# Host lays inputs and outputs out in the order of the partitions: a hybrid streaming trunk without its turning products

### What is the reference?

```python
def run_trunk(x, lp, g_final, past):
    h = x
    mix, st = token_mixers(rmsnorm(h, lp['g_mix']), lp, past)
    h = h + mix
    h = h + hier_moe(rmsnorm(h, lp['g_ffn']), ...)   # top-1 of 4 groups, top-2 of its 8 experts
    return rmsnorm(h, g_final), st

def token_mixers(u, lp, past):
    q, k, v, xb, gb, zc, xbc, dtr = split(u @ lp['w_in'])
    o_a = stick_breaking(q, [k_past, k], [v_past, v])    # 8 heads of 64
    o_b, lru_conv1, lru_h1 = rglru_branch(xb, gb, ...)   # width 512, causal conv of 4
    o_c, ssm_conv1, ssm_h1 = ssd_branch(zc, xbc, dtr, ...)  # 8 heads of 64, state 128
    gates = sigmoid(u @ lp['w_gate'] + lp['b_gate'])
    merged = sum of gates[i] * (o_i @ its rows of w_branch_out)
    return merged @ lp['w_out'], (k, v, lru_conv1, lru_h1, ssm_conv1, ssm_h1)
```

### What was edited?

The host lays out the arrays so that each DMA finds one contiguous run per partition, and takes apart what leaves in that layout. Tokens come with the width on the partitions. Their sum of squares is a product with a matrix of ones, which gives it on every partition: for the first two tiles eight products each, for the others VectorE sums first and one product follows. Past keys, states and parameters need no product any more, and keys, tails and states are stored as they lie. The units of weights, the values' weights and the two blocks of gate weights keep their bytes in the slots (the gate blocks come with their zeros). The first tile's value item takes its passes in another order.

```diff
     for t, (o0, n) in enumerate(TT):
-        src = a["x_prompt"][0, o0:o0 + n, :] if t < NT - 1 else a["x_sample"][0]
-        sp.dma_start(x0[0:n, t, :], src).then_inc(x_in[t], 16)
+        sp.dma_start(xT0[t].rearrange("p k n -> p (k n)"), a["x_cols"][:, KD * o0:KD * (o0 + n)]
+                     ).then_inc(x_in[t], 16)
         if t == 1:
             for c in range(2):
-                sp.dma_start(v_raw[:, 4 * c:4 * c + 4, :],
-                             a["w_in"][0, 512 * c:512 * (c + 1), 1024:1536].rearrange("(k p) n -> p k n", p=P)
-                             ).then_inc(unit_in[3 * c], 16)
+                sp.dma_start(ring[:, 2048 * c:2048 * (c + 1)], a["v_tiles"][c]).then_inc(unit_in[3 * c], 16)
...
-                    sp.dma_start(kp_raw, a["cache_sb_k"][0, 0].rearrange("(b p) h d -> p b (h d)", p=P)
+                    sp.dma_start(kpT.rearrange("p c t -> p (c t)"), a["past_k_cols"]).then_inc(S["kp_in"], 16)
...
-                sp.dma_start(dst, src.rearrange("(k p) n -> p k n", p=P)).then_inc(unit_in[SLOT[u]], 16)
+                sp.dma_start(dst, a["unit_tiles"][u - 1]).then_inc(unit_in[SLOT[u]], 16)
...
-            def x_turn(t):
+            def x_mean(t):   # TensorE
                 n = TT[t][1]
-                z = zz[t % 2]
+                out = zz[t % 2][:, 0, 0:n]
+                if t >= 2:
+                    pe.wait_ge(S["sqs_r"], t - 1)
+                    pe.wait_ge(S["std_r"], t - 1)
+                    pe.matmul(out, ones, sq_sum[t % 2][:, 0:n], start=True, stop=True).then_inc(S["xs_ps"], 1)
+                    return
...
                 for k in range(KD):
-                    m = pe.transpose(z[:, k // 4, (k % 4) * P:(k % 4) * P + n], x0[0:n, t, k * P:(k + 1) * P],
-                                     ident[0:n, 0:n])
-                m.then_inc(S["xt_ps"], 1)
+                    m = pe.matmul(out, ones, x_sq[t][:, k * P:(k + 1) * P], start=k == 0, stop=k == KD - 1)
+                m.then_inc(S["xs_ps"], 1)
...
+                elif kind == "v" and hh == 0:
+                    uh, ur = (x[:, :, 0:P] for x in (u_high_r, u_rest_r))
+                    for k in range(KD):
+                        if k % 2 == 0:
+                            pe.wait_ge(S["high_r"], k // 2 + 1)
+                        pe.matmul(bank, uh[:, k, :], v_high[:, k, :], start=k == 0, stop=False)
+                    pe.wait_ge(S["ut_r"], 1)
+                    for k in range(KD):
+                        pe.matmul(bank, ur[:, k, :], v_high[:, k, :], start=False, stop=False)
+                    for k in range(KD):
+                        if k % 2 == 0:
+                            j = k // 2
+                            pe.wait_ge(*((S["rest_r"], j + 1) if j < NVD else (S["v_rest_p"], j - NVD + 1)))
+                        m = pe.matmul(bank, uh[:, k, :], v_rest[:, k, :], start=False, stop=k == KD - 1)
...
-            def past_keys(i):        # 16 products, with their copies on VectorE
-            def keys_out(t):         # 20 products, with their copies on ScalarE
-            def state_in(_):         # 4 products
-            def tails_turn(_):       # 1 product
-            def state_out(i):        # 8 products
-            def params(_):           # 2 products, and gain_turn 1
...
+            def x_square(t):   # ScalarE
+                act.wait_ge(x_in[t], 16)
...
+                act.activation(x_sq[t % 2][:, 0:KD * n], xT0[t].rearrange("p k n -> p (k n)"), ACT.Square
+                               ).then_inc(S["sq_r"], 1)
+            def x_mean(t):     # ScalarE
+                act.wait_ge(S["xs_ps"], t + 1)
...
+                act.activation(rstd_b[t % 2][:, 0:n], zz[t % 2][:, 0, 0:n], ACT.Sqrt, scale=1.0 / D, bias=eps
+                               ).then_inc(S["std_r"], 1)
...
+            def x_square(t):   # VectorE
...
+                dve.tensor_tensor(u_rest[:, :, o0:o0 + n], xT0[t], bc(gains_mix.unsqueeze(2), P, KD, n), ALU.mult
+                                  ).then_inc(S["xg_r"], 1)
+                if t >= 2:
...
+                    dve.tensor_reduce(sq_sum[t % 2][:, 0:n],
+                                      x_sq[t % 2][:, 0:KD * n].rearrange("p (k n) -> p n k", k=KD), AXX, ALU.add
+                                      ).then_inc(S["sqs_r"], 1)
+            def x_mean(t):     # VectorE
...
+                link(dve.reciprocal(r, r))
+                v = u_rest[:, :, o0:o0 + n]
+                dve.tensor_tensor(v, v, bc(r.unsqueeze(1), P, KD, n), ALU.mult).then_inc(S["ut_u"], 1)
...
+    t["x_cols"] = np.concatenate([x[lo:lo + n].reshape(n, KD, P).transpose(2, 1, 0).reshape(P, -1)
+                                  for lo, n in TT], axis=1)
...
+    t["unit_tiles"] = np.stack([unit_columns(w, u) for u in UNITS[1:]])
```

More of the change, by code:

```diff
@@ L208 @@
 for _t in range(2, NT):
-    job(_t - 1, "x_turn", _t)
+    job(_t - 1, "x_mean", _t)
     job(_t - 1, "u_split", _t)
     if _t + 1 < NT:
-        job(_t - 1, "x_norm", _t + 1)
+        job(_t - 1, "x_square", _t + 1)
 job(NT, "params", 0)
[L214 to L217, removed]
+job(IDX[("q", 0, 0)] + 2, "keys_out", 0)
 job(MIX0 + 1, "dt_turn", 0)
@@ L364, in trunk_and_experts @@
         high_r = [ring_r[:, 2 * s + 1] for s in range(NSLOT)]
+        slot_flat = [ring[:, 2048 * s:2048 * s + 1024] for s in range(NSLOT)]
         v_raw = ring[:, 0:4096].rearrange("p (k n) -> p k n", k=KD)
@@ L407, in trunk_and_experts @@
         z2 = at(z2_off, NT, W)
-        x0 = at(xc_off, NT, D)
+        x_flat = region("x_flat", xc_off, NT * D, F32)
+        xT0 = [x_flat[:, D * t:D * t + KD * n].rearrange("p (k n) -> p k n", k=KD) for t, (_, n) in enumerate(TT)]
         tmp = cut[0]
@@ L416, in trunk_and_experts @@
             raw.append(first[:, 2048 * s:2048 * s + 1024].rearrange("p (k n) -> p k n", k=KD))
+            slot_flat.append(first[:, 2048 * s:2048 * s + 1024])
             rest_r.append(first_r[:, 2 * s])
@@ L431, in trunk_and_experts @@
         vp_sb = at(merged_off + NT * W, KB, W)
[L432 to L436, removed]
+        norm = region("norm", xconv_off, 2 * D + 4 * P, F32)
+        x_sq = [norm[:, D * i:D * (i + 1)] for i in range(2)]
+        sq_sum = [norm[:, 2 * D + P * i:2 * D + P * (i + 1)] for i in range(2)]
+        rstd_b = [norm[:, 2 * D + P * i:2 * D + P * (i + 1)] for i in range(2, 4)]
         dtT = at(z2_off + 1536, T)
@@ L625, in trunk_and_experts @@
         wg_in = [sem(f"wg_in{s}") for s in range(2)]
-        ko_out = [sem(f"ko_out{s}") for s in range(2)]
         u2_out = [sem(f"u2_out{s}") for s in range(2)]
@@ L702, in _ @@
                     reload_x(0)
[L703 to L709, removed]
-                sp.dma_start(dst, src.rearrange("(k p) n -> p k n", p=P)).then_inc(unit_in[SLOT[u]], 16)
+                dst = slot_flat[SLOT[u]]
+                if unit[0] == "branch" and unit[1] == 0:
+                    dst = at(ring_off + 2048 * SLOT[u], 1024)
+                sp.dma_start(dst, a["unit_tiles"][u - 1]).then_inc(unit_in[SLOT[u]], 16)
             last_out = SLOT[OUTU + 3]
@@ L797, in _ @@
                 sp.wait_ge(S["fin_r"], 2 * t + 2)
-                dst = o["y_p"][0, o0:o0 + n, :] if t < NT - 1 else o["y_s"][0]
+                dst = o["y_p"][o0:o0 + n, :] if t < NT - 1 else o["y_s"]
                 sp.dma_start(dst, h[0:n, t, :]).then_inc(S["fin_out"], 16)
             sp.wait_ge(S["fin_out"], 16 * NT)
-            for name, n in (("v_out", 2), ("tl_out", 6), ("so_out", 2)):
+            for name, n in (("v_out", 2), ("tl_out", 1), ("so_out", 2), ("k_out", 1)):
                 sp.wait_ge(S[name], 16 * n)
             for s in range(2):
-                sp.wait_ge(ko_out[s], 16 * ((NT + 1 - s) // 2))
                 sp.wait_ge(u2_out[s], 16 * ((NT + 1 - s) // 2))
@@ L1034, in att_values @@
                 m.then_inc(S["o_r"], 1)
-            def state_in(_):
[L1037 to L1041, removed]
             def ssm_turn(t):
@@ L1122, in ssd_turn @@
                 m.then_inc(S["yt_ps"], 1)
-            def tails_turn(_):
-                pe.wait_ge(S["lru_h"], 2 * WT)
-                pe.wait_ge(S["turn_r"], 2 * NT)
-                pe.transpose(oa[0:TAILS, 0:P], tails, ident).then_inc(S["tl"], 1)
-            def state_out(i):
-                pe.wait_ge(S["h_r"], NT - 1 + i)
-                state = [hT, hS][i]
-                for j in range(WT):
-                    m = pe.transpose(ms[:, j * P:(j + 1) * P], state[:, j * P:(j + 1) * P], ident)
-                m.then_inc(S["so_ps"], 1)
             def ffn_turn(t):
@@ L1329, in over_tables @@
                 m.then_inc(S["route_ps"], 1)
-            steps = {f.__name__: f for f in (past_keys, keys_out, dt_turn, att_scores, att_after, att_values,
-                                             state_in, ssm_turn, lru, ssd_decay, ssd_mix, ssd_turn, tails_turn,
-                                             state_out, ffn_turn, logits, ranks, table, weights, params, x_turn)}
-            pe.wait_ge(S["consts"], 1)
```

(178 more changed lines are left out.)

188 lines of the change are left out of this document (50 added, 138 removed).

### What did one profiled run look like?

One profiled execution on the slowest core, in us unless ns is written; L12 is line 12 of the kernel. 1 busy time (PEld: TensorE's weight loads), 2 busy tenths in 40 slices (PEclk: granted clock), 3 DMA queues, 4 the chain that ended last, 5 costly groups with the idle time before them and its releaser, 6 DMA issues.

```text
span 1184.5 us, 16742 instructions
## 1 busy us (share of the span) xinstructions
PE 1110.0 (94%) x6636; PEld 783.2 (66%) x6636; DVE 531.9 (45%) x995; ACT 331.7 (28%) x561; POOL 224.7 (19%) x242
## 2 busy tenths in 40 slices
PE   5999999999999999999999679999999989998996
PEld 4899878789988899999999633344334333333342
DVE  4332878763356645534335732333333333332344
ACT  4324434443466444344331201111111111111113
POOL 6000432324413365522210000000000000000000
PEclk9999999999999999999999779999999999999998
DMA  9469553463312122253282579999999999999982
GB/s 191 113 101 114 58 54 45 48 52 37 111 43 68 55 58 85 63 152 90 72 318 100 210 284 430 382 428 429 426 429 427 426 429 427 429 426 428 429 340 82
DMA packets 93868, 263.16 MB, mean 222 GB/s; under 512 B 5084, under 2 KB 73912, under 8 KB 81384
## 3 DMA queue, kind: packets, MB, share of 16 engines
q1 hardware_dynamic: 87216, 250.36, 61.8%
q0 software_dynamic: 3456, 6.58, 1.7%
q10 hardware_dynamic: 3128, 5.29, 1.2%
HBM read 258.24 MB, written 7.64 MB: 224 GB/s over the span
## 4 chain that ended last, share of the span: by engine, by line
PE 65%; DMA 25%; DVE 5%; issue 2%; ACT 2%; SPq 0%; POOL 0%; DVEq 0%; ACTq 0%; POOLq 0%
DMA arena<-in_w_expert_up 20%; PE za L1232 13%; PE pj L836 11%; PE pj L837 11%; PE pj L838 11%; DMA ring<-in_w_in 3%; PE zb L1247 3%; PE pj L870 2%; PE pj L842 1%; PE pj L843 1%; PE ms L1155 1%; DVE arena L2027 1%; PE zb L991 1%; PE zb L1103 1%; PE oa L1020 1%
## 5 line engine op out<-in xcount | busy, mean ns | idle before, releaser
L1232 PE MATMUL za<-arena 128*64 128x512 f32 x1024 | 234.0, 611 | 22.5 <-DMA arena<-in_w_expert_up 20.6
L836 PE MATMUL pj<-u_high_r,ring_r 128*128 128x288 f32 x736 | 224.1, 305 | 0.1
L837 PE MATMUL pj<-u_rest_r,ring_r 128*128 128x288 f32 x736 | 216.8, 294 | 0.0
L838 PE MATMUL pj<-u_high_r,ring_r 128*128 128x288 f32 x736 | 216.7, 294 | 0.0
L1232 PEld LDWEIGHTS za<-arena 128*64 128x64 f32 x1024 | 73.8, 140 | 173.7 <-issue 141.3
L836 PEld LDWEIGHTS pj<-u_high_r,ring_r 128*128 128x128 f32 x736 | 138.2, 188 | 13.4 <-issue 11.6
L837 PEld LDWEIGHTS pj<-u_rest_r,ring_r 128*128 128x128 f32 x736 | 138.3, 188 | 0.6
L838 PEld LDWEIGHTS pj<-u_high_r,ring_r 128*128 128x128 f32 x736 | 138.1, 188 | 0.0
L1857 DVE TENSOR_TENSOR ring_r<-ring,ring_r 128x1024 fp32r<-128x1024 f32 x62 | 78.3, 1267 | 101.1 <-ACT ring_r L1405 101.0
L1247 PE MATMUL zb<-arena 128*64 128x512 f32 x512 | 113.6, 595 | 3.8 <-DVE arena L2366 1.3
L1247 PEld LDWEIGHTS zb<-arena 128*64 128x64 f32 x512 | 36.2, 137 | 74.2 <-issue 71.4
(11 more groups left out here) (487 smaller groups left out, 2027.5 us busy)
## 6 DMA issues: line engine op xcount, KB each, us to landing
arena<-in_w_expert_gate SPq DMA_DIRECT2D x32, 2048.0 KB, 26.5
arena<-in_w_expert_down SPq DMA_DIRECT2D x32, 2048.0 KB, 17.2
arena<-in_w_expert_up SPq DMA_DIRECT2D x29, 2048.0 KB, 18.2
ring<-in_w_in SPq DMA_DIRECT2D x26, 512.0 KB, 8.5
ring<-in_w_gate SPq DMA_DIRECT2D x24, 512.0 KB, 3.8
arena<-in_x_prompt SPq DMA_DIRECT2D x8, 512.0 KB, 4.5
ring<-in_w_branch_out SPq DMA_DIRECT2D x8, 512.0 KB, 3.4
arena<-in_w_expert_up SPq DMA_DIRECT2D x4, 1024.0 KB, 16.7
```

The source lines that it names most:

```text
L836: pe.matmul(out, left[0], right[0], start=k == 0, stop=False)
L837: pe.matmul(out, left[0], right[1], start=False, stop=False)
L838: return pe.matmul(out, left[1], right[0], start=False, stop=k == last - 1)
L1232: m = pe.matmul(za[j * BLK:(j + 1) * BLK, b, :], xT[spare][:, k, j * BLK:(j + 1) * BLK], w[:, j * KD + k, :], start=k == 0, stop=k == KD - 1)
```

### How fast was the old version?

| | us |
|---|---|
| median of three runs (lowest to highest) | 1182.77 (1181.59 to 1183.57) |
| span of the profiled execution | 1184.5 |
| TensorE busy with matmuls | 1110.0 (94%) |
| VectorE busy | 531.9 (45%) |
| ScalarE busy | 331.7 (28%) |
| mean DMA rate over the span | 222 GB/s |

### What was expected?

The prediction took TensorE's start and product count to bound the front, and the experts' weight stream at 425 GB/s the last part. 1182.8 less 8.5 less 8 is 1166.3 us, stated as 1167 us, range 1160 to 1174 us.

### Did it help?

The kernel now needs 0.71% less time.

The changed kernel takes 1174.82 us, the median of five runs (1171.33 to 1176.11), as against 1182.77 us before: 8 us faster, a ratio of 0.9929 with a 95% interval of 0.9910 to 0.9948. Run again beside the experiments it had 0.9942 (0.9923 to 0.9960), so the gain is 6 to 8 us. The span of the profiled execution is 1169.5 us; it was the quickest of the five. The trace before, with its span of 1184.5 us, is therefore of an execution some 4 us slower than the median. So the two traces lie 15.0 us apart where the medians lie 8 us apart, and not every difference between them is the change's.

The account below looks back on a forecast made before the run.

Parts of the forecast that it names:

- TensorE without gaps in the front, and the experts' stream moving with the front: Front part: TensorE nearly gapless once begun; whatever is saved there moves the experts' weight stream forward about one for one.
- The first product of the values begins 8 to 10 us earlier, counted as 8.5 us: Start: quicker loads put TensorE's first value product at 12 to 14 us instead of 22.07 us; 8.5 us counted.
- VectorE's second multiplication and sum fit beside 5 to 6 us of value products per tile: Value products: VectorE's added work per tile should fit beside TensorE's 5 to 6 us per tile.
- Some 73 products at 0.11 us are 8 us: Front part, TensorE: about 92 turning products go, 19 replace them; some 73 fewer at 0.11 us, about 8 us.
- The microsecond taken off for the new chain: First value items: a microsecond may be lost while the tiles' new chain feeds them, so 1167 instead of 1166.3 us.
- the strongest other way: Start: longer VectorE and ScalarE chain, loads no faster, starves first value items and adds a wait; 1187 us, slower 0.02.
- term of the start: Start of TensorE's value products: 8 to 10 us gained by quicker loads, 8.5 us counted.

### Why was the prediction wrong?

The prediction said faster, 1167 us with a range of 1160 to 1174 us, from two gains of about the same size: 8.5 us at the start, by loads in long runs, and 8 us by some 73 fewer products. The kernel took 1174.8 us. The main cause of the gain, as far as runs show it, is the products that are gone: with 36 of them put back, and nothing else, the changed kernel lost 4.0 us of its 6 to 8 us, and from the last value product to the first attention scores it needs 55.5 us where the kernel before needs 60.9 us. The miss comes from the start: the loads gained 4.0 us there, half of what was counted, and the new chain of the tokens lost them again. What makes up the rest of the gain stays open; a stop at the kernel's end, told below, is one candidate.

- **TensorE without gaps in the front, and the experts' stream moving with the front.** Right behind the values: from there to the attention TensorE is busy for 55.00 of 55.00 us (51 to 106 us; before, 59.56 of 60), so products cost what they take. The stream follows: from the first product of the experts to the last group of eight it is 469.1 us before, and 467.7 and 470.5 us in two traces of the changed kernel. During the values TensorE does wait, in both kernels.

- **The first product of the values begins 8 to 10 us earlier, counted as 8.5 us.** This step failed first in its reading of the profile. It took the row at 22.07 us on the chain for the beginning; it is a resumption, behind the load that landed at 18.5 us and the splits that followed. The timeline of the kernel before shows both:

```profile
15.09 0.79 PE L836 MATMUL pj<-ring_r,u_high_r 128*128 128x512 f32 x1 [4.28 <-DVE u_rest_r L1845]
...
22.07 0.50 PE L836 MATMUL pj<-ring_r,u_high_r 128*128 128x512 f32 x1 [2.12 <-POOL ring_r L2527]
```

  The changed kernel begins at 13.36 us, inside the 12 to 14 us that were forecast, but that is 1.7 us earlier and not 8.5 us. The item ends at about 22.1 us, where it ended at about 26.6 us, so 4.5 us were to be had. With the loads alone laid out in long runs the values ended 4.0 us earlier than before, which is the size of the term by itself.

- **VectorE's second multiplication and sum fit beside 5 to 6 us of value products per tile.** This overlap failed, and it cost the rest. TensorE takes its work in order, and the mean of each later tile stands in front of the value item of the tile before it. The mean waits for VectorE's sum (1.86 us for a whole tile), which comes last in a loop of reciprocal, scaling, ScalarE's rounding, subtraction and gains. From the mean of the third tile to that of the fourth the loop takes 8.8 us (25.32 to 34.13 us), and the mean with the products of one tile about 7 us, part of them at the low clock. TensorE stood for 3.3, 1.5 and 1.4 us, 6.2 us together, and the last value product started at 50.8 us, where it was 50.5 us before. With eight products with ones instead of VectorE's sum at these tiles, all three waits were gone, the last value product started at 47.3 us and the kernel was 6.0 us faster.

- **GpSimd's part in it.** The second tile's scaling and subtraction took 2.43 and 2.20 us, where the same operations take 1.23 us at the later tiles; GpSimd's two subtractions ran from 15.28 to 21.26 us, and took 3.0 us each. In the trace before they took 2.3 us each and VectorE was slowed there too (2.68 us for a scaling of 0.75 us). The Trainium skill, GPSIMD Engine Reference, section 1, states that GpSimd shares its interfaces to SBUF, the memory on the core, with VectorE and contends with those of its instructions that run in a 2-port perf mode or have two inputs there. The trace agrees, with 2.43 us as against 1.23 us for the same two-input operation. No run took this away, so its share of the first wait of 3.3 us stays open.

- **Some 73 products at 0.11 us are 8 us.** The price was right: 36 of them are worth 4.0 us, 0.11 us each. Of the 5.4 us gained between the values and the scores, 4.0 us are those 36; two products of the parameters and gaps of 0.4 us make up part of the rest, and some 0.8 us of it stays open. But 21 of the 73 are those of the later tiles, and they went into the start, where waits took their place. There the price was also wrong for what was added: a product with ones is two matmuls in the trace (eight take 1.95 us, 0.24 us each), and TensorE's count falls by 54 and not by 73 (6636 to 6582). The 13 of the states and tails come to 1.4 us by that price; the traces after the scores differ by more than that from one execution to the next (from the scores to the first expert 578.2 and 581.6 us in two traces of the changed kernel, 581.9 us before), so it is not shown.

- **The microsecond taken off for the new chain, and the strongest other way.** The prediction named this very chain as the way to a slower kernel, and gave it one microsecond in the sum. It took the whole term of the start and more: the last value product starts 0.3 us later than before in one trace of the changed kernel and 2.9 us later in another, although the loads alone brought it forward by 4.0 us.

- **The end of the kernel, which the prediction left alone.** After the last expert products TensorE stops for 4.25 us in the trace before, and waits there for nothing that the profile shows ("issue"). The changed kernel does not stop:

```profile
1162.39 1.94 PE L1247 MATMUL zb<-arena 128*64 128x512 f32 x8
1168.58 2.82 PE L1179 MATMUL pj<-arena,low 128*128 128x512 f32 x4 [4.25 <-issue]
```

```profile
1152.19 1.94 PE L1187 MATMUL zb<-arena 128*64 128x512 f32 x8
1154.06 1.98 PE L1119 MATMUL pj<-arena,low 128*128 128x512 f32 x4
```

  From that last group to the end it takes 22.1 us before, 18.7 us with the loads alone laid out in long runs (a stop of 2.20 us), and 17.3 to 17.4 us in all four traces of the changed kernel and its variants. Of the difference between the traces before and after, 4.8 us lie here, about as much as the products are worth. The trace before is of an execution some 4 us above the median, so how much of this is in the medians, and whether it is the change's doing, is not shown.

### What carries over to other kernels?

Read the beginning of an engine's work from its timeline, not from the chain: a row of the chain can be a resumption after a wait. Before work is moved from one engine to another to save a few products, lay out the loop for one tile over all engines, in the order of their queues, and compare it with the time the busy engine needs for the tile; here eight products, together 1.95 us, on the busiest engine were cheaper than a sum of 1.86 us on an engine that is busy for only 46% of the kernel (though for 8.8 of 10 us just there), since TensorE had to wait for that sum. Products that lie in a stretch without gaps are worth their time: 36 of them at 0.11 us were 4.0 us. And look at which execution a trace shows: here the two traces differ by nearly twice what the medians do.

### What was not expected of the hardware?

- What short runs cost depended on the tensor. Units of 512 KB in runs of 512 bytes landed after 8.5 us (median) from `w_in`, whose rows are 16,416 bytes long, and after 3.8 us from `w_gate`, whose rows are 12,288 bytes long; in runs of 4 KB the units that go into the ring, of all tensors together, take 3.3 us. Between 80 and 130 us, with units of `w_in`, the same 88 GB/s took a DMA share of 0.82 before and of 0.26 after; between 450 and 560 us, with units of `w_gate` and `w_branch_out` above all, 96 GB/s took 0.33 and 99 GB/s took 0.29. The Trainium skill, DMA: Bandwidth & Descriptors, in its specifications gives 512 bytes as the least transfer for line rate. The units of `w_gate` nearly agree with that, those of `w_in` do not, and there the measurement decides. Whether the rows' length is the cause was not tried.
- Short stops of TensorE cost more than themselves. After it had stood for 3.3 us, the granted clock between 25 and 35 us was 0.84 in one trace of the changed kernel and 0.75 in another, and the same value product took 0.43 us from start to start instead of 0.23 us. In the second trace the clock fell again after the third stop (0.89 between 35 and 50 us), and the values ended 2.6 us later. With the sums as products, and no stop, it was 1.00 in both stretches. Two levels stand behind these means, 1.2 and 2.4 GHz: in the first trace the granted clock was 0.51 between 25.8 and 28.2 us and 1.00 between 28.4 and 32 us. The Trainium skill, TensorE: Matmul & The Clock Gate, part 1, says that the throttled state is the default and that activity releases it; the traces agree, with 0.51 behind the stop and 1.00 with the products that followed.
